# The start of a hybrid decoder layer: second tile's loads and sums of squares behind the modulation, phase weights awaited where used, the conv state doubled by ScalarE

## What was changed

The loads of the second tile of x wait for the fifteenth modulation block of weights (ada 14) instead of the eleventh (ada 10). The sums of squares of the second and the sample tile stand after all sixteen modulation blocks, each behind one pair of products of the first tile (rx, hg). The wait for the masks and phase weights moves from the head of the mixing work to the step that expands them. GpSimd issues the load of WPH ahead of those of cs_in and h_in. ScalarE, not GpSimd, doubles the conv state, at the same step.

```diff
@@ TensorE, and the same two places in ScalarE's program
-            t0, t1, ts = pass_tiles(0)
-            rms("n1", 0, t0)
+            rms("n1", 0, pass_tiles(0)[0])
             for k in range(8):
                 adaln(8 + k)
                 adaln(k)
-                if k == 5:
-                    rms("n1", 0, t1)
-                    rms("n1", 0, ts)
...
                             for j in (0, 1):
                                 rx_tile("rx", j, *got[2 * j], ct, rx_a)
                                 rx_tile("hg", j, *got[2 * j + 1], ct, gelu_a)
+                                if p == 0 and ct.idx == 0:
+                                    rms("n1", 0, tiles[1 + j])
@@ TensorE, step cv
-                            w.wait_ge(*halo_p.at("old"))
+                            w.wait_ge(*old_a.at())
@@ ScalarE, step rx
+                        if p == 0 and i == 4:
+                            old = UP[:, :, NB + NPH:NB + NPH + NB * NS]
+                            w.wait_ge(*cs_in.at())
+                            e.activation(out=old, in_=old, func=AF.Copy, scale=2.0).then_inc(*old_a.up())
@@ VectorE, head of a pass
-                w.wait_ge(*idn_in.at())
-                w.wait_ge(*wph_in.at())
@@ VectorE, step cw
+                        w.wait_ge(*idn_in.at())
+                        w.wait_ge(*wph_in.at())
@@ GpSimd
                 if p == 0:
                     feed(4)
-                    e.dma_start(out=old, in_=dram["cs_in"]).then_inc(*cs_in.up())
+                    e.dma_start(out=WPH, in_=dram["w_ph"]).then_inc(*wph_in.up())
+                    e.dma_start(out=UP[:, :, NB + NPH:NB + NPH + NB * NS], in_=dram["cs_in"]).then_inc(*cs_in.up())
                     e.dma_start(out=st("h_s"), in_=dram["h_in"]).then_inc(*st_in[2].up())
-                    e.dma_start(out=WPH, in_=dram["w_ph"]).then_inc(*wph_in.up())
...
-                        if p == 0 and i == 4:
-                            w.wait_ge(*cs_in.at())
-                            e.tensor_scalar(out=old, in0=old, scalar1=2.0, scalar2=None, op0=ALU.mult).then_inc(*halo_p.up("old"))
@@ SyncE
                             if t == 1 and ch == 0:
-                                w.wait_ge(*mm.at("ada", 10))
+                                w.wait_ge(*mm.at("ada", 14))
```

More of the change, by code:

```diff
@@ L265, in build @@
         up_a, upc_p, dg3_v, ffg_a, gv_v = sig("up_a"), sig("upc_p"), sig("dg3_v"), sig("ffg_a"), sig("gv_v")
-        csn_p, mgb_a = sig("csn_p"), sig("mgb_a")
+        csn_p, mgb_a, old_a = sig("csn_p"), sig("mgb_a"), sig("old_a")
         def x_ready(w, p, ch, ti, since):
@@ L1144, in pool_program @@
                     e.tensor_copy(out=UP[:, :, 0:NB], in_=UH).then_inc(*halo_p.up("u", p))
-                old = UP[:, :, NB + NPH:NB + NPH + NB * NS]
                 if p == 0:
                     feed(4)
-                    e.dma_start(out=old, in_=dram["cs_in"]).then_inc(*cs_in.up())
+                    e.dma_start(out=WPH, in_=dram["w_ph"]).then_inc(*wph_in.up())
+                    e.dma_start(out=UP[:, :, NB + NPH:NB + NPH + NB * NS], in_=dram["cs_in"]).then_inc(*cs_in.up())
                     e.dma_start(out=st("h_s"), in_=dram["h_in"]).then_inc(*st_in[2].up())
-                    e.dma_start(out=WPH, in_=dram["w_ph"]).then_inc(*wph_in.up())
                     w.wait_ge(*st_in[1].at())
```

## What the kernel has to compute

```
mod = silu(c) @ w_ada + b_ada        -> shift1, scale1, gate1, shift2, scale2, gate2
h   = RMSNorm(x) * (1 + scale1) + shift1
z   = h @ w_in                        -> conf_v, conf_g, rnn_x, rnn_gate, mg_a, mg_b
u   = conf_v * sigmoid(conf_g)
u   = causal_depthwise_conv(conf_state, u, width 31);  u = silu(layernorm(u));  y_a = u @ w_conf_out
xr  = causal_depthwise_conv(rnn_state, rnn_x, width 4)
r, i = sigmoid(block_diag(xr @ w_rg)), sigmoid(block_diag(xr @ w_ig));  h_t = a_t h_{t-1} + ...
y_b = (h * gelu(rnn_gate)) @ w_rnn_out
x   = x + gate1 * ((sigmoid(mg_a) * y_a + sigmoid(mg_b) * y_b) @ w_out)
then a gated feed-forward with a width-3 conv, and a final RMSNorm
```

## The kernel as it stood

| what | value |
|---|---|
| time, median of 3 runs | 1600.26 us (1599.69 to 1792.55) |
| profiled execution, its own time | 1588.91 us |
| its span on the slowest core | 1587.3 us |
| spans of the 8 cores | 1571.2 to 1587.3 us |
| TensorE busy | 1448.0 us, 91% |
| VectorE busy | 938.3 us, 59% |
| ScalarE busy | 664.2 us, 42% |
| TensorE busy from 40 to 60 us | 6.17 us |
| TensorE busy from 100 to 120 us | 7.52 us, at a granted clock of 0.71 |
| TensorE busy from 140 to 160 us | 10.46 us, at 0.74 |
| TensorE busy in each 20 us from 160 to 240 us | 20.00 us, at 1.00 |

### Profiler output for the unedited kernel

One profiled execution on the slowest core, in us unless ns is written; L12 is line 12 of the kernel. 1 busy time (PEld: TensorE's weight loads), 2 busy tenths in 40 slices (PEclk: granted clock), 3 DMA queues, 4 the chain that ended last, 5 costly groups with the idle time before them and its releaser, 6 DMA issues.

```text
span 1587.3 us, 27214 instructions; the slowest of 8 cores (1571.2 to 1587.3 us)
## 1 busy us (share of the span) xinstructions
PE 1448.0 (91%) x8476; PEld 727.8 (46%) x8476; DVE 938.3 (59%) x1467; ACT 664.2 (42%) x1158; POOL 338.1 (21%) x835
## 2 busy tenths in 40 slices
PE   2567999999998999999998799998999899999994
PEld 1233556665544455555543344455544344444441
DVE  2449788877657353353345698888766634443345
ACT  3324667667004423322335456675710433223323
POOL 3024222113201222122220132213111121222120
PEclk9988999999998999999999799999999999999997
DMA  9573646449984243343351485434486424443342
GB/s 187 107 90 63 99 65 99 72 76 177 163 212 74 44 68 41 54 71 43 49 110 21 105 166 94 76 61 68 73 151 130 68 38 63 70 72 48 52 71 109
DMA packets 114408, 138.82 MB, mean 87 GB/s; under 512 B 24016, under 2 KB 65136, under 8 KB 114272
## 3 DMA queue, kind: packets, MB, share of 16 engines
q0 software_dynamic: 74064, 101.43, 43.5%
q1 hardware_dynamic: 40208, 35.67, 7.9%
HBM read 213.96 MB, written 12.32 MB: 143 GB/s over the span
## 4 chain that ended last, share of the span: by engine, by line
PE 80%; DVE 6%; DMA 6%; issue 4%; ACT 2%; POOL 1%; DVEq 0%; SPq 0%; ACTq 0%; POOLq 0%
PE psb L369 32%; PE psb L581 21%; PE psb L600 8%; PE psb L420 4%; PE psb L555 4%; PE psb L513 4%; PE psb L503 3%; DVE GT L823 2%; DMA X<-xT 2%; DMA WB<-w_co 2%; DMA WB<-w_ada 1%; PE psb L394 1%; DVE STAT L906 1%; DMA WPH<-w_ph 1%; ACT SQ L626 1%
## 5 line engine op out<-in xcount | busy, mean ns | idle before, releaser
L581 PE MATMUL psb<-H,WB 128*128 128x512 bf16 (+1 forms) x1920 | 367.2, 350 | 6.2 <-DVE H L832 4.5
L369 PE MATMUL psb<-H,WB 128*128 128x512 bf16 (+1 forms) x1920 | 360.8, 347 | 0.4 <-DVE US L930 0.4
L581 PEld LDWEIGHTS psb<-H,WB 128*128 128x128 bf16 x1920 | 173.9, 98 | 193.1 <-issue 15.7
L369 PEld LDWEIGHTS psb<-H,WB 128*128 128x128 bf16 x1920 | 172.8, 98 | 180.8 <-issue 1.6
L1057 DVE SCALAR_TENSOR_TENSOR GV<-psb,PV,FT 128x512 bf16<-128x512 f32 (+1 forms) x120 | 78.0, 669 | 286.1 <-ACT FT L795 270.5
L783 ACT ACTIVATE UPB<-psb 128x512 bf16<-128x512 f32 (+1 forms) x240 | 123.2, 532 | 254.1 <-PE psb L581 230.7
L863 DVE SCALAR_TENSOR_TENSOR X<-psb,MOD,X 128x512 f32<-128x512 f32 x224 | 164.6, 749 | 109.8 <-PE psb L369 65.1
L795 ACT ACTIVATE FT<-psb,PV 128x512 f32<-128x512 f32 (+1 forms) x120 | 74.3, 623 | 186.8 <-PE psb L600 182.0
L369 PE MATMUL psb<-GV,WB 128*128 128x512 bf16 (+1 forms) x800 | 148.7, 347 | 0.0
L600 PE MATMUL psb<-UPB,DG 128*128 128x512 bf16 (+1 forms) x720 | 141.3, 348 | 1.3 <-POOL UPB L1227 1.3
L1123 POOL DMA_DIRECT2D WB<-w_in x104 | 55.9, 538 | 296.0 <-PE psb L369 102.9
(11 more groups left out here) (137 smaller groups left out, 1713.5 us busy)
## 6 DMA issues: line engine op xcount, KB each, us to landing
WB<-w_in POOLq DMA_DIRECT2D x104, 256.0 KB, 4.8
WB<-w_up POOLq DMA_DIRECT2D x96, 256.0 KB, 4.7
X<-xT SPq DMA_DIRECT2D x48, 256.0 KB, 11.3
WB<-w_ada POOLq DMA_DIRECT2D x48, 256.0 KB, 7.0
WB<-w_dn POOLq DMA_DIRECT2D x96, 128.0 KB, 2.9
yT<-X SPq DMA_DIRECT2D x32, 256.0 KB, 2.3
WB<-w_ro POOLq DMA_DIRECT2D x32, 160.0 KB, 4.7
UP<-US SPq DMA_DIRECT2D x64, 64.0 KB, 3.7
```

The lines of the kernel that those rows point to most:

```text
L369: ins = e.matmul(PSB[b][:, 0:ct.cn], lhsT=wt[:, k, :], rhs=rhs(k, ct), start=(k == 0), stop=(k == kc - 1))
L581: ins = e.matmul(PSB[b][:, 0:ct.cn], lhsT=wt[:, k, :], rhs=hr(k, ct), start=(k == 0), stop=(k == 7))
```

## A guess before measuring

The prediction took TensorE's waits behind input loads and VectorE in the first 160 us as the bound. Three terms gave 31 us for VectorE, 32 for TensorE; it took 29, forecasting 1571 us, range 1562 to 1585.

## Timing with the edit

The kernel now needs 1.3% less time.

The changed kernel takes 0.9873 of the time of the kernel before (95% interval 0.9827 to 0.9919, both on the same chip): about 20 us less (13 to 28), near 1578 us. Two of its executions, 1578.55 and 1577.27 us, stand against 1594.66 to 1600.26 us. In the others, the profiled one of 1619.15 us among them, some or all of the cores of one half ran at a lower granted clock than the rest (0.94 to 0.95 against 0.97 in the profiled one), so they are left out, and the trace is read on core 0, of the other half. Its cores 0 to 3 had a median span of 1565.4 us, 12.7 less than the 1578.1 us of the same cores in the profiled execution before, which at 1588.91 us was itself 11 us under the times of its kernel.

The account below looks back on a forecast made before the run.

Parts of the forecast that it names:

- What bounds the start: First 160 us: TensorE stands behind input loads, then VectorE; busy without a break afterwards, so time won ahead of 150 us reaches the end.
- First term: Start, three tiles: same bytes land near 57 us, VectorE normalizes the second tile from about 56 us, not 64; 8 us, 4 to 10.
- the predicted 31 us: VectorE's u: sum of the gains for VectorE, moving it from 148.4 to about 117 us.
- Second term: First convolution, at 102.9 us after 20.3 us on phase weights: begins after GpSimd's halo copies, 22 to 23 us earlier, 8 included.
- Third term: State doubling leaves GpSimd: VectorE's 9.1 us instruction returns to 0.75; ScalarE pays about 4.8 us, mostly hidden; 8.4 us gained.
- The discount of 3 us: Whole kernel: gain taken as 29 us instead of 32, as ScalarE's long instruction and later weights will cost something.
- The way it could end slower: Second tile's loads, behind more weight slabs, land 25 us later, plus ScalarE's 5 us: about 1604 us; slower by over 2% 0.03.

## Review

### Why the prediction was right in its direction and too high in its gain

Forecast were 1571 us, 29 us less than before, in a range of 1562 to 1585; measured were 20 us less, 13 to 28 by the interval. The main cause of the gain: VectorE no longer stands 20 us behind the load of the phase weights before its first convolution, nor about 9 us behind GpSimd's doubling of the conv state. Each part put alone into the kernel before shows it: the weights' wait alone brought 14 us (ratio 0.9912, 0.9887 to 0.9936), the doubling on ScalarE alone 12 us (0.9927, 0.9901 to 0.9953). The new order of the second tile's loads and sums took some back: alone it made the kernel 8 us slower (1.0049, 1.0020 to 1.0078).

Point by point:

- **What bounds the start.** The prediction said that TensorE stands behind loads and then behind VectorE, and that what is won ahead of 150 us reaches the end. In the main it held: VectorE's first u came 18.9 us sooner and the time fell by 20 us. That TensorE is busy without a break from there on holds only to some 400 us: between 400 and 560 us it waits once for a slab of w_co, 1.2 to 9.0 us by core in the kernel before and 3.5 to 11.4 us with the phase weights' wait moved alone, so single executions give and take several microseconds there.
- **First term, 8 us from the new order: this step failed.** The prediction took it that the DMA queues are full in either order, so that the same bytes land near 57 us, and that VectorE then starts the second tile near 56 us, 8 us sooner. The row it read, ScalarE's 128x128 square at 56.89 us, is of the sample tile: the last square of the second tile (128x512) starts at 50.30 us on that core and at 51.7 on core 0. Nor were the bytes the same. SyncE now issued the second tile's loads from 38.3 us, not from 24.4, and the modulation, done sooner, freed places in the weight ring, so that GpSimd issued at 38.8 to 44.5 us four slabs that it issued after 62 us before: from 20 to 66 us core 0 moved 5.26 MB of weights instead of 4.22, beside 2.63 MB of x. With the sums put ahead of the products, so that each load's arrival is seen, the last load of the second tile was squared at 60.7 us instead of 51.7; how much of these 9 us the later start costs and how much the four slabs, no run separates. And the sums had been put behind products: these waited for a weight slab until 54.3 us, took 6.0 us, then came outputs and a table load, so ScalarE began its squares at 62.15 us and VectorE the second tile at 71.3 us on core 0 (69.5 by the median of cores 0 to 3, against 65.5 before). The place of the sums is what held VectorE back: with the second tile's sums ahead of the products it started that tile at 64.4 us, late loads or not, and lost time only at the sample tile, whose sums still stood behind products. With the loads and all the sums back in their old places, VectorE's first u came at 125.5 us, 4.5 us sooner than with the whole change. A gain of 8 us was in truth a loss of some 4: these 12 us are what the predicted 31 us at the first u lack of being 18.9.
- **Second term, the phase weights.** Without the 8 us it forecast 14 to 15 us, bounded by GpSimd's halo copies. With the wait moved alone, 13.5 us were measured at the first u; the first convolution, at 88.5 us on core 0, did wait for those copies and nothing else. The size was right.
- **Third term, the doubling: 8.4 us.** With the doubling on ScalarE alone, 9.2 us were measured at the first u. ScalarE took 3.63 us where 4.8 were estimated, and they were hidden.
- **The discount of 3 us**, from 32 to 29, for ScalarE's long instruction and late weights stood for nothing that the runs showed at the first u; what was missing lay in the first term. The time still fell inside the range because the other two terms carried it.
- **The way it could end slower**, with the second tile's loads behind more slabs and 25 us late, named the right place, and a size far too large: the last load was 9 us later, VectorE's start on the tile 4 us, not enough to undo the rest.

Two pages of the Trainium skill bear on these steps. "SBUF — State Buffer", section "SBUF: two separate sides", states that VectorE, in instructions with two SBUF inputs among others, and a GpSimd instruction that reads SBUF share one pair of ports that whoever starts first holds for the whole instruction. The trace agrees: beside GpSimd's 11.08 us a VectorE instruction of 0.75 us took 9.13 us and ended within 1.2 us of GpSimd's end, and with ScalarE doubling instead it took 0.76. "DMA: Bandwidth & Descriptors", section "Issuing engines are not separate DMA queues", states that DMAs issued by different engines end on the same 16 DMA engines and interleave. The trace agrees here too: with SyncE's loads of the second tile started at 25.2 us instead of 38.3, GpSimd's modulation slabs came later, the last block being computed at 51.1 us instead of 43.6.

What stays open: the new order alone cost 8 us in time (3 to 12) and 3.8 us at the first u. Its traces show a further loss between 395 us and the end, some 4 us more than the kernel with the phase weights' wait moved alone loses there against the same trace of the kernel before, and its cause was not followed. With the loads and sums in their old places and the other two parts kept, one time counts (1568.1 us), so by how much that kernel beats the change is known from the 4.5 us at the first u (3.7 on the same four cores), not from times with an interval. Loads started early together with sums ahead of the products were not run.

### What to carry to other kernels

Where transfers already fill the queues, as they did here to about 56 us of the kernel before, a new order of them moves waiting about; before counting on it, see which engine's earlier end frees a ring of buffers, and what that ring will load at once. Check which tile a row of a profile belongs to, by its shape, before a term rests on it. Do not put a statistic that another engine waits for behind a product whose weights may still be on the way: it inherits that wait. Put a wait for a constant where the constant is used, and give a large in-place operation to an engine that does not hold up the one on the critical chain.

### What the runs showed that was not expected

- The time that VectorE and GpSimd stand in each other's way depends little on where they meet: 9.13 us for one instruction in the kernel before, 10.13 us for two with the weights' wait moved, which is 8.4 and 8.5 us more than they take alone, beside GpSimd's 11.08 and 10.55 us.
- ScalarE doubles 128x4096 bf16 values in 3.63 us, where GpSimd needs 11.08 us.
- In the change on core 0 TensorE's granted clock was at 0.50, its 1.2 GHz level, in two stretches: from about 62.8 to 69.5 us (0.51 as read), after TensorE had been idle for 10.4 us before 54.3 us and again for 2.6 us before 62.9; and from 76.5 to 86.4 us, right behind 4 us in which it did little but small sums of squares. The kernel before had 0.53 from 76.5 to 79.7 us and 1.00, the 2.4 GHz level, from 80 to 95 us. The end of the tiles was hardly set by it: TensorE's last product of them ended 1.8 us behind VectorE's last normalized column, and 1.6 us in the kernel before.
